# Five more weight pairs of a decoder layer's second feed-forward held in idle tiles, fetched on GpSimd's queue

### What does this kernel compute?

```python
def swiglu_ffn(h, w_gu, w_down):
    gate, up = jnp.split(h @ w_gu, 2, axis=-1)
    return (jax.nn.silu(gate) * up) @ w_down

x = x + 0.5 * swiglu_ffn(rms_norm(x, ffn1_norm[l]), ffn1_w_gu[l], ffn1_w_down[l])
h = rms_norm(x, mix_norm[l])
q, k, v, c_pre, b_post, u, g_attn, g_conv = split_cols(h @ w_in[l], IN_WIDTHS)
attn = sliding_window_gqa(q, k, v, positions, rel_bias, sinks[l])
conv = b_post * short_conv(c_pre * u, conv_w[l])
merged = jax.nn.sigmoid(g_attn) * attn + jax.nn.sigmoid(g_conv) * conv
x = x + merged @ w_out[l]
x = x + memory_cross_attention(rms_norm(x, xattn_norm[l]), rms_norm(mem, mem_norm[l]), ...)
x = x + 0.5 * swiglu_ffn(rms_norm(x, ffn2_norm[l]), ffn2_w_gu[l], ffn2_w_down[l])
return rms_norm(x, final_norm)
```

### What was edited?

Five more pairs get a place outside of the ring: the second gate-and-up pair of the chunks 0 and 1, and `down` of the chunks 0, 2 and 3. They lie in the space of tiles that are done with: the bias, the memory keys, the normed memory, the memory values, and the attention's weights. GpSimd's queue fetches them, each after a wait for the last reader of its space. The final gain, until now spread over the partitions by SyncE's queue from one row during the second feed-forward, comes as a full array on GpSimd's queue, after the memory values. The third of the older held pairs is fetched two blocks earlier.

```diff
-AHEAD_PAIRS = [FIRST[("down", 1, c)] // 2 for c in (1, 4, 7)]
-AHEAD_AT = [FIRST[("mv", 0)] + n for n in (10, 14, 18)]
+HOMES = ("bias", "keys", "memory", "values", "weights")
+AHEAD_PAIRS = [FIRST[("down", 1, c)] // 2 for c in (1, 4, 7)] + [
+    FIRST[("gu", 1, 0)] // 2 + 1, FIRST[("gu", 1, 1)] // 2 + 1] + [FIRST[("down", 1, c)] // 2 for c in (0, 2, 3)]
+AHEAD_AT = [FIRST[("mv", 0)] + n for n in (10, 14, 16)]
...
             if n // 2 in AHEAD_PAIRS:
-                return ahead[:, 2 * AHEAD_PAIRS.index(n // 2) + n % 2, :]
+                k = AHEAD_PAIRS.index(n // 2)
+                return ahead[:, 2 * k + n % 2, :] if k < 3 else home[HOMES[k - 3]][:, n % 2, :]
...
-                if 2 * m == FIRST[("gu", 1, 4)]:
-                    sp.wait_ge(block_done, END[("mv", 1)])
-                    sp.dma_start(gfin[:, :], bass.AP(final_gain.tensor, 0, [[0, P], [1, D]])).then_inc(gfin_in, 16)
...
+            def fetch_home(name):
+                k = 3 + HOMES.index(name)
+                pool.dma_start(home[name][:, :, :].rearrange("p a n -> p (a n)"), weights[AHEAD_PAIRS[k], :, :]
+                               ).then_inc(ahead_in[k], 16)
+
+            pool.wait_ge(p_turned, PAIRS)
+            fetch_home("bias")
+            pool.wait_ge(xqk_done, 2)
+            fetch_home("keys")
+            pool.wait_ge(block_done, END[("mv", 1)])
+            pool.dma_start(gfin[:, :], final_gain).then_inc(gfin_in, 16)
+            fetch_home("memory")
+            pool.wait_ge(xpv_done, 2)
+            fetch_home("values")
+            fetch_home("weights")
+
             pool.wait_ge(gfin_in, 16)
...
-        "final_gain": final_norm,
+        "final_gain": np.tile(final_norm.reshape(1, D), (P, 1)),
```

More of the change, by code:

```diff
@@ L153, in build @@
         hT = sb("hT", [P, 2, DT, 2 * P], F32R)
[L154 to L157, removed]
+        memhT, gfin, result, ahead_memory = overlay([("memhT", [P, 2, DT, M], F32R)],
+                                                    [("gfin", [P, D], F32), ("result", [P, D], F32),
+                                                     ("ahead_memory", [P, 2, BLOCK], F32)])
+        kmT, ahead_keys, ipos, ihigh, ilow, fhigh, flow, dhigh, dlow, wrap, mask, near = overlay(
+            [("kmT", [P, DT, M], F32)], [("ahead_keys", [P, 2, BLOCK], F32)],
             [("ipos", [P, 3 * P + 3], I32), ("ihigh", [P, 3 * P + 3], I32), ("ilow", [P, 3 * P + 3], I32),
@@ L161, in build @@
              ("near", [P, KEYS], BF16)])
-        bias, vm = overlay([("bias", [P, HEADS, KEYS + 1], F32)], [("vm", [P, MT, D], F32)])
+        bias, vm, ahead_bias, ahead_values = overlay(
+            [("bias", [P, HEADS, KEYS + 1], F32)], [("vm", [P, MT, D], F32), ("ahead_bias", [P, 2, BLOCK], F32)],
+            [("ahead_values", [P, 2, BLOCK], F32)])
         (sil, act, actT, early, memx, memtok, hot, inrange, rep,
-         qtok, att, qT, pt, xqT, kz, vv, cv, ktok, gc, rbc, cuw, cuv, ahead_pad, ahead) = overlay(
+         qtok, att, qT, pt, xqT, kz, vv, cv, ktok, gc, rbc, cuw, cuv, ahead_pad, ahead_weights, ahead) = overlay(
             [("sil", [P, 2, 2, FC], F32), ("act", [P, 2, 2, FC], F32), ("actT", [P, 2, 2, 2 * FC], F32R),
@@ L172, in build @@
              ("rbc", [P, 2 * P], F32), ("cuw", [P, 2, 2, CONV_TOK], F32), ("cuv", [P, 2, CONV_TOK], F32)],
-            [("ahead_pad", [P, 2 * D + 2 * DT * P + 16 * P], F32), ("ahead", [P, 2 * len(AHEAD_PAIRS), BLOCK], F32)])
+            [("ahead_pad", [P, 2 * D + DT * P + 8 * P], F32), ("ahead_weights", [P, 2, BLOCK], F32),
+             ("ahead", [P, 6, BLOCK], F32)])
         junk = sb("junk", [P, D], BF16)
@@ L254, in build @@
         px = pt
+        home = {"bias": ahead_bias, "keys": ahead_keys, "memory": ahead_memory, "values": ahead_values,
+                "weights": ahead_weights}
         gn = held[:, AT_GAINS:AT_TABLE].rearrange("p (n c) -> p n c", n=5)
```

### What does the profiler show before the change?

One profiled execution on the slowest core, in us unless ns is written; L12 is line 12 of the kernel. 1 busy time (PEld: TensorE's weight loads), 2 busy tenths in 40 slices (PEclk: granted clock), 3 DMA queues, 4 the chain that ended last, 5 costly groups with the idle time before them and its releaser, 6 DMA issues.

```text
span 515.9 us, 8166 instructions; the slowest of 8 cores (508.0 to 515.9 us)
## 1 busy us (share of the span) xinstructions
PE 493.6 (96%) x2528; PEld 415.5 (81%) x2528; DVE 383.2 (74%) x494; ACT 327.8 (64%) x471; POOL 35.4 (7%) x66
## 2 busy tenths in 40 slices
PE   5799999999999999999999999999999999879995
PEld 5587888888888888988999888988888777658783
DVE  2487747766987778567988978985854888779894
ACT  3466444346445434588787888677665795767783
POOL 0003201110110000101121001000000000000000
PEclk9799999999999999999999999999999999999999
DMA  7998887447365635448965675996997979998961
GB/s 154 313 321 238 301 308 255 126 168 247 111 211 210 246 114 220 156 137 278 318 238 205 231 267 212 335 328 229 286 357 255 289 239 260 347 339 276 322 252 42
DMA packets 19450, 125.65 MB, mean 244 GB/s; under 512 B 2576, under 2 KB 2960, under 8 KB 4944
## 3 DMA queue, kind: packets, MB, share of 16 engines
q1 hardware_dynamic: 17712, 120.33, 69.3%
q0 software_dynamic: 1408, 4.46, 3.3%
q10 hardware_dynamic: 288, 0.34, 0.2%
HBM read 124.53 MB, written 0.59 MB: 243 GB/s over the span
## 4 chain that ended last, share of the span: by engine, by line
PE 76%; DMA 12%; DVE 4%; issue 4%; ACT 2%; SPq 1%; ACTq 0%; DVEq 0%
PE bank L423 21%; PE bank L425 21%; PE bank L424 21%; DMA raw<-in_weights 12%; PE bank L463 4%; DVE wsp L1083 3%; PE bank L464 2%; PE bank L646 1%; PE bank L526 1%; PE bank L489 1%; ACT wsp L804 1%; PE bank L750 1%; PE bank L632 1%; PE bank L544 1%; PE bank L731 1%
## 5 line engine op out<-in xcount | busy, mean ns | idle before, releaser
L804 ACT ACTIVATE wsp<-raw 128x1024 fp32r<-128x1024 f32 x214 | 221.0, 1058 | 114.8 <-PE bank L425 81.5
L1083 DVE TENSOR_TENSOR wsp<-raw,wsp 128x1024 fp32r<-128x1024 f32 x214 | 252.8, 1228 | 19.8 <-ACT wsp L804 18.7
L423 PE MATMUL bank<-wsp,hT 128*128 128x512 f32 x376 | 150.6, 401 | 13.2 <-DVE wsp L1134 7.0
L425 PE MATMUL bank<-wsp,hT 128*128 128x512 f32 x376 | 147.7, 393 | 0.0
L424 PE MATMUL bank<-wsp,hT 128*128 128x512 f32 x376 | 147.5, 392 | 0.0
L423 PEld LDWEIGHTS bank<-wsp,hT 128*128 128x128 f32 x376 | 71.3, 190 | 31.9 <-issue 18.0
L425 PEld LDWEIGHTS bank<-wsp,hT 128*128 128x128 f32 x376 | 71.2, 189 | 15.4
L424 PEld LDWEIGHTS bank<-wsp,hT 128*128 128x128 f32 x376 | 71.4, 190 | 13.8
L423 PE MATMUL bank<-wsp,actT 128*128 128x512 f32 x132 | 53.6, 406 | 0.3 <-DVE actT L1118 0.3
L425 PE MATMUL bank<-wsp,actT 128*128 128x512 f32 x132 | 52.1, 395 | 0.0
L424 PE MATMUL bank<-wsp,actT 128*128 128x512 f32 x132 | 52.0, 394 | 0.0
(11 more groups left out here) (172 smaller groups left out, 552.7 us busy)
## 6 DMA issues: line engine op xcount, KB each, us to landing
raw<-in_weights SPq DMA_DIRECT2D x107, 1024.0 KB, 7.1
ahead<-in_weights SPq DMA_DIRECT2D x3, 1024.0 KB, 12.7
rep<-rel_dram POOLq DMA_DIRECT2D x32, 64.0 KB, 3.6
raw<-in_weights SPq DMA_DIRECT2D x3, 512.0 KB, 13.4
xs<-in_x SPq DMA_DIRECT2D x1, 1024.0 KB, 22.8
memtok<-in_mem POOLq DMA_DIRECT2D x1, 1024.0 KB, 10.9
memx<-in_memT POOLq DMA_DIRECT2D x1, 1024.0 KB, 15.8
early<-in_xT SPq DMA_DIRECT2D x3, 256.0 KB, 10.9
```

The costliest lines, as they stand in the source:

```text
L423: pe.matmul(o, lhs[0], rhs[0], start=start, stop=False)
L425: return pe.matmul(o, lhs[1], rhs[0], start=False, stop=stop)
L804: e.activation(wsp[:, n % SPLIT, 0, :], come(n), ACT.Copy).then_inc(high_made, 1)
L1083: e.tensor_tensor(wsp[:, n % SPLIT, 1, :], come(n), wsp[:, n % SPLIT, 0, :].bitcast(F32), ALU.subtract).then_inc(low_made, 1)
```

### How long did it take before?

| | us |
|---|---|
| median of 3 runs | 519.29 |
| lowest, highest | 517.48, 536.51 |
| profiled execution: its time | 517.58 |
| profiled execution: its span | 515.9 |
| TensorE busy | 493.6 |
| VectorE busy | 383.2 |
| ScalarE busy | 327.8 |
| GpSimd busy | 35.4 |
| median from issue to landing, a 1 MB pair into the ring | 7.1 |
| the same, a 1 MB pair into `ahead` | 12.7 |

### What happened to the run time?

New time over old: 0.987, so faster.

The changed kernel took 512.23 us (median of 5 runs) where the kernel before took 517.48 us in runs beside it; the ratio is 0.987, with a 95% interval of 0.9829 to 0.9911; of 517.48 us the ratio is worth 6.7 us, the interval 4.6 to 8.8.

What follows compares the result with a forecast made beforehand. Weight transfers were taken to bound the second feed-forward: 6.2 us of missing instructions, 5.5 us by idle time, taken as 6.5 us with a little for the stage's start and nothing given back. Predicted 512.5 us, range 507 to 519.

Steps and rivals of the forecast that it cites:

- Transfers bound the second feed-forward, and the stall to be won is about 6 us: Second feed-forward, 420 to 480 us: 28 missing TensorE instructions at 0.222 us, 6.2 us; TensorE's idle time there, 5.5 us.
- The DMA engines have room ahead of the stage: Before the second feed-forward: room of 12% from 320 to 340 us and 17% from 380 to 400 us.
- Give nothing back: Rest of the kernel: no loss was taken off the 6.5 us gain, and nothing else on the path was to change.
- The number: Whole kernel: a gain of 6.5 us, with a little for the start of the stage, and a time of 512.5 us.
- The three late pairs are not needed before about 429 us: Second feed-forward: three pairs fetched from about 390 us need not be there before about 429 us.
- The gain's transfer out of the ring's queue adds to it: Second feed-forward: 512 KB of final gain leaves the ring's queue beside five 1 MB pairs; not priced separately.
- The strongest way to a slower kernel was that GpSimd's transfers slow the ring where it is tight: Shared DMA engines: two thirds of 18 us of transfer delays the ring, half the gain stays, about 528 us; chance 0.06.

### Why was the prediction right?

The forecast was 512.5 us and the measurement 512.23 us; the direction and the mechanism were right, the size nearly so, and the closeness of the number is in part luck. The steps, one by one:

- *Transfers bound the second feed-forward, and the stall to be won is about 6 us* (28 TensorE instructions missing from three windows of 20 us, at 0.222 us each). Right. The time from the first to the last gating (the product of the gate's silu and up, once for each of the 11 chunks) fell from a mean of 82.1 to 76.0 us over the eight cores, 6.1 us, and TensorE went from 74.41 to 79.85 us busy out of 80 between 420 and 500 us on the slowest core. This is the main cause of the measured outcome: weights that the ring could fetch only during the stage, with the DMA engines 96% busy, now come earlier, 2.8 MB of them between 393 and 420 us, where the engines had been 72% busy and are now 100%.
- *The DMA engines have room ahead of the stage.* Right in sum, but not for the reason of spare bytes alone. With only the three `down` pairs held (fetched from about 393 us on GpSimd's queue), the stage behind still took 76.3 us, but 4.9 us were lost at its start, from the memory values to the first gating, because the ring's pairs for the first chunks had to share the DMA engines with them; moving an older held pair back in SyncE's queue changed that by 0.2 us only. With only the two gate-and-up pairs held, the start was undisturbed, but the stage took 79.4 us, hardly less than the 79.9 us with the gain alone moved. So the two kinds of pair work together: the gate-and-up pairs, fetched early, free the ring just when the `down` pairs use the DMA engines, and the `down` pairs use the time that the gate-and-up pairs free. The prediction named this in half a sentence (the ring's need falls as the first chunks come from held tiles) and priced neither side.
- *Give nothing back.* Wrong by about 0.9 us before the stage and 0.5 us behind it. The pair fetched at about 322 us shares the DMA engines with the ring where that is tight as well; the stretch from the mixer's start to the memory values grew from 164.7 to 165.6 us on the mean, and by 1.9 us between the slowest cores of the two, while with the gain alone moved, or with only the three `down` pairs held, where that pair is not fetched early, it stayed at 164.7 and 164.8 us. A DMA busy share of 88% there was read as 12% of room; for a ring of four pairs it was not. The 0.5 us, from the last gating to the end, were not followed up.
- *The number.* The 6.5 us were taken off 519.29 us, the median of the three runs then known; beside the changed kernel the one before took 517.48 us. On the slowest cores the stage gave 7.9 us, more than was priced, and 1.9 us before it and 0.4 us behind it went the other way, which were priced at nothing; with 0.6 us less elsewhere the span fell by 6.2 us. That these errors and the high starting point nearly cancel is luck.
- *The three late pairs are not needed before about 429 us.* Too late: the first of them was read from 422.3 us on the slowest core. It had landed at 410.4 us, so nothing hung on it.
- *The gain's transfer out of the ring's queue adds to it.* Right alone, nothing on top: moved alone it gave 515.11 us (518.88 us beside it) and 2.2 us of the stage, but with the five pairs held and the gain put back the kernel took 511.73 us, the same as with both.
- *The strongest way to a slower kernel was that GpSimd's transfers slow the ring where it is tight.* It exists: it is the 4.9 us of the kernel with only three pairs. With the two gate-and-up pairs held as well, the start took 41.6 us again, though a ring pair still took a median of 13.7 us to land on core 0: the pairs wanted next are then already in their tiles.

The queue counts as much as the tiles. With the same five tiles filled from SyncE's own queue, in the one order that was tried, the ratio to the kernel before was 1.0011 (0.9976 to 1.0046): the waits for the tiles and the held pairs then stood before ring pairs that were wanted sooner.

### What carries over to other kernels?

A prefetch pays when it fills idle transfer time and its bytes have a place of their own until they are used; so look for the stretch where the DMA engines are idle ahead of the one where they are saturated, and take as many bytes across as that idle time holds. Hold apart both the blocks that are wanted first, fetched early, and later ones, whose transfers then run while the first are in use; with the gain moved, either kind alone won 0.4 to 0.5% here, no more than the gain's move by itself (0.8%), and both together 1.3%. Prefetches that must wait for a tile to come free are a case for another queue than that of the stream that the consumer is waiting for: here the same pairs won 1.3% from another queue and nothing from the stream's own.

### What did the runs show of the hardware?

Two queues with work came to share the DMA engines evenly. On core 0 of the changed kernel, from 398 to 416 us, with q1 the ring and q0 GpSimd's (packets, MB, share of 16 engines):

```profile
q1 hardware_dynamic: 447, 3.22, 51.0%
q0 software_dynamic: 462, 2.96, 48.8%
```

So a held pair, though nobody waits for it yet, takes as much as the pair that TensorE needs next: a ring pair took a median of 13.7 us from issue to landing in this window, and 6.6 us in the same window of core 0 before the change. The Trainium skill, "DMA: Bandwidth & Descriptors", section "Queues, rings and completion order", says that each DMA engine takes turns among the queues that have work for it, one packet at a time; the trace agrees in this window, with 447 and 462 packets.

The even share did not come at once. In the kernel with only the three `down` pairs held, core 0 issued a ring pair at 395.93 us while GpSimd's queue was full of pairs. First from 396 to 400 us, then from 400 to 407 us:

```profile
q1 hardware_dynamic: 5, 0.03, 1.9%
```

```profile
q1 hardware_dynamic: 156, 1.15, 44.0%
```

So the pair stood for 4 us with almost nothing moved, and then had nearly half; on each of the other seven cores, too, there are 2 us behind the issue of a ring pair in which the ring moved at most one packet. Why the turns begin so late was not found, and no run tells it.

A stall of TensorE can be followed by a lower clock. In the kernel with only the three `down` pairs, TensorE on core 0 was busy for 2.07 us of the 5 from 405 to 410 us, and in the next 5 us its granted clock was 0.66 of 2.4 GHz, a mean of its two levels (1.2 and 2.4 GHz), and it got through 14 instructions, where the changed kernel had 24 at a clock of 1.00 in the same window. The granted clock fell on six of the eight cores. On cores 2 and 6 it stayed at 1.00 through their stalls (2.93 and 2.18 us busy out of 5 from 410 to 415 us), and yet the start of their stage took 46.6 and 46.1 us, against 46.5 us on the mean: the next ring pairs landed there only at about 418 us, so no run here shows that the lower clock cost time of its own.
